# A mixture of experts whose weights arrive in three transfers of 2 MB a round, each into two neighbouring slots

## The diff under test

Two neighbouring slots become one pair with one semaphore. One transfer loads a whole matrix of an expert (2 MB) into a pair; each partition still receives runs of 8 KB, now two in a transfer. A load waits until TensorE has used both slots of the pair (`o + 1 - 6` where it was `o - 6`), and ScalarE's wait for either slot is a wait for the pair's transfer. The splits and the matmuls stay as they are, slot by slot.

```diff
--- before
+++ after
@@ the slots of the weights and their semaphores @@
         MS = 6
-        m_raw = [place(f"m_raw{c}", o_raw + c * CHUNK, [P, CHUNK]) for c in range(MS)]
+        m_pair = [place(f"m_pair{c}", o_raw + 2 * c * CHUNK, [P, 2, CHUNK]) for c in range(MS // 2)]
+        m_raw = [m_pair[c // 2][:, c % 2, :] for c in range(MS)]
...
-        m_in = [sem(f"m_in{c}") for c in range(MS)]
-        GATE_C, UP_C, DOWN_C = 0, 2, 4
+        m_in = [sem(f"m_in{c}") for c in range(MS // 2)]
...
-        def load_expert(sp, e, c, s):
-            which, part = c // 2, c % 2
+        def load_expert(sp, e, which, j):
             name = ("w_exp_gate_2", "w_exp_up_2", "w_exp_down_2")[which]
-            rows, cols = (4, DE) if which < 2 else (2, D)
-            first = e if isinstance(e, int) else None
-            rows_of = slice(part * rows * P, (part + 1) * rows * P)
-            w = IN[name][0][first:first + 1, rows_of, :] if first is not None else IN[name][0][bass.ds(e, 1), rows_of, :]
-            sp.dma_start(m_raw[s][:], w.rearrange("e (p k) n -> p (e k n)", p=P)).then_inc(m_in[s], 16)
+            w = IN[name][0][e:e + 1, :, :] if isinstance(e, int) else IN[name][0][bass.ds(e, 1), :, :]
+            k = 4 if which < 2 else 2
+            sp.dma_start(m_pair[j][:].rearrange("p a (k n) -> p a k n", k=k),
+                         w.rearrange("e (a p k) n -> p (e a) k n", a=2, p=P, k=k)).then_inc(m_in[j], 16)
@@ SyncE, the first loads @@
-                for s, (e, c) in enumerate(((0, GATE_C), (0, GATE_C + 1), (0, UP_C), (0, UP_C + 1), (1, GATE_C), (1, GATE_C + 1))):
-                    load_expert(sp, e, c, s)
+                for j, (e, which) in enumerate(((0, 0), (0, 1), (1, 0))):
+                    load_expert(sp, e, which, j)
@@ SyncE, the loads of a round (the first round, the extra rounds and the last load likewise) @@
-                def load(e, c, b, o):
-                    sp.wait_ge(m_used, seen(b, o - 6))
-                    load_expert(sp, e, c, o % MS)
+                def load(e, which, b, o):
+                    sp.wait_ge(m_used, seen(b, o + 1 - 6))
+                    load_expert(sp, e, which, (o % MS) // 2)
...
                 def round_of(b, e, before):
-                    for i in range(2):
-                        load(e, GATE_C + i, b, i - 2)
-                    for i in range(2):
-                        load(e, UP_C + i, b, i)
-                    for i in range(2):
-                        load(before, DOWN_C + i, b, 2 + i)
+                    load(e, 0, b, -2)
+                    load(e, 1, b, 0)
+                    load(before, 2, b, 2)
@@ ScalarE, the high parts (once in the phase before, once in the rounds) @@
                 def high(b, o, landed):
                     s = o % MS
-                    act.wait_ge(m_in[s], landed)
+                    act.wait_ge(m_in[s // 2], landed)
                     nc.scalar.activation(m_hi[s][:], m_raw[s][:], ACT.Copy).then_inc(m_split, 1)
```

More of the change, by code:

```diff
@@ L2614, in _ @@
                         s = d // 2
-                        act.wait_ge(m_in[s], 16)
+                        act.wait_ge(m_in[s // 2], 16)
                         nc.scalar.activation(m_hi[s][:], m_raw[s][:], ACT.Copy).then_inc(m_split, 1)
@@ L2662, in _ @@
             def _(sp):
-                def load(e, c, b, o):
-                    sp.wait_ge(m_used, seen(b, o - 6))
-                    load_expert(sp, e, c, o % MS)
+                def load(e, which, b, o):
+                    sp.wait_ge(m_used, seen(b, o + 1 - 6))
+                    load_expert(sp, e, which, (o % MS) // 2)
                 def first_round():
-                    for i in range(2):
-                        load(1, UP_C + i, 1, i)
-                    for i in range(2):
-                        load(0, DOWN_C + i, 1, 2 + i)
+                    load(1, 1, 1, 0)
+                    load(0, 2, 1, 2)
                 def round_of(b, e, before):
-                    for i in range(2):
-                        load(e, GATE_C + i, b, i - 2)
-                    for i in range(2):
-                        load(e, UP_C + i, b, i)
-                    for i in range(2):
-                        load(before, DOWN_C + i, b, 2 + i)
+                    load(e, 0, b, -2)
+                    load(e, 1, b, 0)
+                    load(before, 2, b, 2)
                 def over_expert(b):
@@ L2690, in _ @@
                         e = over_expert(b)
[L2691 to L2694, removed]
+                        load(e, 0, b, -2)
+                        load(e, 1, b, 0)
                         before = sp.value_load(table[0:1, bass.ds(b + (T_L - NE), 1)], min_val=0, max_val=NE - 1)
-                        for i in range(2):
-                            load(before, DOWN_C + i, b, 2 + i)
+                        load(before, 2, b, 2)
                 final = sp.value_load(table[0:1, bass.ds(n + (T_L - NE), 1)], min_val=0, max_val=NE - 1)
-                for i in range(2):
-                    load(final, DOWN_C + i, n, i - 2)
+                load(final, 2, n, -2)
                 sp.dma_start(mod_g2[:], mod_hold[:, 2 * D:]).then_inc(mod_in, 16)
```

## The program it belongs to

```python
D_MODEL, SEQ, N_EXPERTS, TOP_K, D_EXPERT, MOE_BLOCK = 1024, 512, 32, 2, 512, 128

def hierarchical_moe(h, w_rg, b_rg, w_re, b_re, w1, w3, w2):
    ...
    def expert_block(args):
        xb, e = args
        return jnp.dot(jax.nn.silu(jnp.dot(xb, w1[e])) * jnp.dot(xb, w3[e]), w2[e])

    y_pad = lax.map(expert_block, (h_pad, block_e)).reshape(P, D)
    ...
    return jnp.sum(y_assign * weights[:, :, None], axis=1)
```

## The kernel as it stood

| what | value |
|---|---|
| time, median of 3 runs | 2047.64 us (2043.73 to 2048.58) |
| the profiled execution | 2040.65 us, its span 2038.8 us |
| mean granted TensorE clock over the span | 0.974 |
| 1700 to 1800 us, in the mixture: TensorE busy | 100.00 us of 100 |
| the same stretch: VectorE, ScalarE busy | 91.44 us, 81.24 us |
| the same stretch: granted clock, DMA busy share, rate | 1.00, 1.00, 375 GB/s |
| 1500 to 1900 us: ScalarE waiting for gate, up, down weights | 41.6, 17.8, 8.3 us (longest 2.5 us) |
| 1500 to 1900 us: DMA busy share | 0.99 to 1.00 |

### Its profile

The page is one execution under the profiler, slowest core; times in us unless marked ns, Lnnn a source line. Parts: engine busy times, 40 slices in busy tenths (PEclk is TensorE's granted clock), DMA queues, the critical chain, the costliest instruction groups (busy, mean ns, idle before and its releaser), DMA issues. The chain is left out here.

```text
span 2038.8 us, 24064 instructions
## 1 busy us (share of the span) xinstructions
PE 1949.3 (96%) x8922; PEld 1581.6 (78%) x8922; DVE 1347.1 (66%) x1423; ACT 895.6 (44%) x981; POOL 520.8 (26%) x266
## 2 busy tenths in 40 slices
PE   7998999999999999999999999998999999999993
PEld 5876887888888878768887786886888888888882
DVE  5539757666664568343054563747999998999994
ACT  2224324322324441231003213235888887888873
POOL 3520014000000005525562553510122222322222
PEclk8999899999999989999999999989999999999996
DMA  5311102656553322343325261332999999999994
GB/s 172 110 62 63 33 23 94 207 174 200 203 176 122 106 91 66 99 157 104 100 86 227 83 247 42 127 135 76 349 374 382 371 370 373 377 384 378 368 357 155
DMA packets 115163, 388.51 MB, mean 191 GB/s; under 512 B 21333, under 2 KB 23668, under 8 KB 88334
## 3 DMA queue, kind: packets, MB, share of 16 engines
q1 hardware_dynamic: 98656, 353.00, 48.1%
q10 hardware_dynamic: 10382, 25.42, 3.9%
q0 software_dynamic: 6048, 9.03, 1.2%
HBM read 355.06 MB, written 45.35 MB: 196 GB/s over the span
## 5 line engine op out<-in xcount | busy, mean ns | idle before, releaser
L2866 DVE TENSOR_TENSOR m_lo<-m_raw,m_hi 128x2048 fp32r<-128x2048 f32 x200 | 448.6, 2284 | 6.1 <-ACT m_hi L2794 6.0
L2794 ACT ACTIVATE m_hi<-m_raw 128x2048 fp32r<-128x2048 f32 x200 | 383.2, 1921 | 99.2 <-DMA m_raw<-in_w_exp_gate_dram 60.0
L264 PE MATMUL ps<-xhi,whi 128*128 128x512 f32 x936 | 373.9, 400 | 9.0 <-DVE xlo L459 6.1
L266 PE MATMUL ps<-xhi,wlo 128*128 128x512 f32 x936 | 366.0, 391 | 0.0
L265 PE MATMUL ps<-xlo,whi 128*128 128x512 f32 x936 | 365.7, 391 | 0.0
L241 POOL TENSOR_SCALAR whi<-raw 128x2048 fp32r<-128x2048 f32 (+1 forms) x55 | 104.2, 1895 | 861.5 <-PE ps L266 721.9
L243 POOL TENSOR_TENSOR wlo<-raw,whi 128x2048 fp32r<-128x2048 f32 (+1 forms) x55 | 254.5, 4627 | 4.6
L264 PE MATMUL ps<-m_hi,xt_hi 128*128 128x512 f32 x544 | 218.6, 402 | 2.3 <-DVE xt_lo L2871 1.2
L264 PEld LDWEIGHTS ps<-xhi,whi 128*128 128x128 f32 x936 | 176.6, 189 | 52.2 <-issue 11.0
L265 PE MATMUL ps<-m_lo,xt_hi 128*128 128x512 f32 x544 | 215.6, 396 | 0.0
L266 PE MATMUL ps<-m_hi,xt_lo 128*128 128x512 f32 x544 | 214.2, 394 | 0.0
(11 more groups left out here) (460 smaller groups left out, 3090.1 us busy)
## 6 DMA issues: line engine op xcount, KB each, us to landing
m_raw<-in_w_exp_gate_dram SPq DMA_DIRECT2D x68, 1024.0 KB, 5.2
m_raw<-in_w_exp_up_dram SPq DMA_DIRECT2D x68, 1024.0 KB, 5.2
m_raw<-in_w_exp_down_dram SPq DMA_DIRECT2D x68, 1024.0 KB, 5.0
raw<-in_w_in_dram SPq DMA_DIRECT2D x42, 1024.0 KB, 5.3
ada_w<-in_w_ada_dram ACTq DMA_DIRECT2D x48, 512.0 KB, 4.3
y_rows<-xhi SPq DMA_DIRECT2D x39, 512.0 KB, 7.3
raw<-in_w_up_dram SPq DMA_DIRECT2D x16, 1024.0 KB, 5.7
raw<-in_w_down_dram SPq DMA_DIRECT2D x16, 1024.0 KB, 5.1
```

Of the source, the lines that this page charges most:

```text
L264: nc.tensor.matmul(o, lh, rh, start=start, stop=False)
L266: return nc.tensor.matmul(o, ll, rh, start=False, stop=stop)
L2794: nc.scalar.activation(m_hi[s][:], m_raw[s][:], ACT.Copy).then_inc(m_split, 1)
L2866: nc.vector.tensor_tensor(m_lo[s][:], m_raw[s][:], m_hi[s][:].bitcast(F32), ALU.subtract).then_inc(m_low, 1)
```

## Timing with the edit

Run time went up by 6.7%.

| | before | after |
|---|---|---|
| median | 2048.11 us (4 runs) | 2184.84 us (2176.76 to 2191.07, 4 runs) |
| ratio to before, 95% interval | | 1.0674 (1.0650 to 1.0698) |
| profiled execution, span | 2038.8 us | 2174.9 us |
| mean granted clock over the span | 0.974 | 0.955 |

The kernel became 137 us slower, in the direction of the prediction but outside its range (2102 to 2166 us). The loss lies in the rounds: `xt_lo` came every 17.13 us before and every 21.21 us after (means of 33 rounds, from VectorE's timelines), and 33 x 4.08 = 135 us. First the groups of the kernel after that answer to the earlier trace rows, 1500 to 1900 us: busy us, mean ns of one, idle time before and what ended it.

What follows compares the result with a forecast made beforehand. TensorE was taken to set the pace until the gate pair's loop of 19.8 us exceeded the round by 2.7 us; 32 x 2.7 = 86 us, plus a few at start and end, gave 2136 us, between 2102 and 2166.

Steps and rivals of the forecast that it cites:

- What TensorE and the DMA did before: In the mixture before the change: TensorE busy 100%, a round 17.12 us; DMA at 0.99, ScalarE's waits at most 2.5 us.
- The loop through the gate pair: From one round's gate products to the next: the pair closes a loop of 19.8 us, 2.7 us over the present round.
- The landing of 2 MB: Load of a pair in the gate loop: 7.8 us by the nearest load of that size, against 5.2 us for 1 MB.
- The rival: Gate pair's load: 2 MB land in 5.2 us, loop 17.2 us, time near 2049 us; within 0.3% had chance 0.06.
- The passes behind the landing: After the gate pair lands: ScalarE's two high parts 3.84 us, tokens' high part 1.05, VectorE's tokens' low part 1.22.
- the sum: Gate loop: 5.6 + 7.8 + 3.84 + 1.05 + 1.22 + 0.3 = 19.8 us a round.
- The products of the gate pair: TensorE's use of both gate slots: 24 matmuls of a 17.12 us round, about 5.6 us.
- both delays: At a pair's load: first slot reloaded only when the second is used up; data count as landed only when all 2 MB have.

## Review

### Why the direction was right and the size was not

**The main cause.** The pair makes a chain from one round's gate products to the next longer than the round. TensorE must use up both slots, 2 MB must land, ScalarE must make two high parts and the tokens' high part, VectorE the tokens' low part, and only then do the next gate products begin. A round was 17.1 us before; between 1450 and 1900 us of the kernel after it took 21.5 us on average: 7.9 landing, 6.0 splits, 7.5 gate products. Of the 4.4 us, 3.0 are the chain at the full clock (20.1 us, with products of 6.2 us as measured where the clock stayed at 1.00) and 1.4 the slower clock that TensorE was granted after its pause, the 2.8 us of a round, on average, in which it waited for the tokens' low part. Over 32 rounds that is 97 + 44 = 141 us, beside the 137 us measured.

**What TensorE and the DMA did before: right.** The forecast said that TensorE sets the pace and that the waits for the DMA end before it runs dry. Before, TensorE was busy for all of the 400 us from 1500 to 1900 us, as forecast. After the change it is busy for 346.5 of them, and the DMA engines, which looked just as full, fall from a share of 0.99 to 0.79.

**The loop through the gate pair: right.** With the gate weights alone put back to two transfers of 1 MB the kernel took 2078.18 us (1.0125 of before), with up and down still in pairs. With all pairs kept and only the tokens' split moved ahead of the gate weights it took 2097.1 us. Both cut the loop from one round's gate products to the next, one at the load, one behind it.

**The landing of 2 MB: right.** It was put at 7.8 us by a single load of that size elsewhere in the program, and the loads of the pairs landed in 7.8 to 7.9 us at the median. The rival, that 2 MB might land in the 5.2 us of 1 MB, fell with these landings alone. The passes behind the landing came out at 6.0 us against 6.1 in the sum. The Trainium skill ("DMA: Bandwidth & Descriptors", section "Rules for kernel authors") asks for transfers of at least 1 MiB over 128 partitions for the highest bandwidth; both versions keep to that, so by that rule the larger transfer had little to win. The traces agree: 376 GB/s at a DMA share of 0.99 with 1 MB and 299 GB/s at a share of 0.79 with 2 MB are both about 380 GB/s for a full share. The rate fell because loads now wait for slots: for 49 of the 400 us no weight load was under way (worked out from the issues and landings).

**The products of the gate pair, put at 5.6 us: wrong.** This is the step that failed. The sum gave 19.8 us a round, 2.7 us over the old one, and 2136 us. It took the gate products, a third of a round's matmuls, at the pace of a TensorE that never pauses, though the same sum says that TensorE will pause for 2.7 us in every round. From the end of the tokens' split to the next load the trace shows 6.2 us where the clock held, against 5.9 with the 0.3 us allowed for issue and semaphores, and 7.5 us on average, because in fifteen of twenty-one rounds the granted clock was at 0.5 for some or all of the 6 us behind the pause. The slower clock is 1.4 of the 1.6 us that were missing. With the pause filled by eleven matmuls that serve nothing, the clock went back to 1.00, this part to 6.2 us in every round, and the time to 2150.75 us: without the slower clock the loop is 20.5 us, near the 19.8 us of the forecast, and the time lies inside the forecast range. The page "TensorE: Matmul & The Clock Gate" of the Trainium skill (Part 1, "What's actually happening") says that the array's clock is throttled by default and released by activity; the trace agrees, 0.50 after an idle stretch of 2.8 us and 1.00 from about 6 us later in one round. The forecast had neither a term nor a rival for the clock, and so its upper end, 2166 us, lay below the result.

**Release or landing: both.** With all six loads of 1 MB again, the kernel took 2061.41 us (1.0057) when ScalarE still waited for both loads of a matrix together, and 2084.25 us (1.0183) when both were still issued only after TensorE had used both slots. The prediction named both delays and priced them together, as one landing of 2 MB. Each by itself costs a small part of the 137 us, 13 and 35 us, and the two together cost far more than their sum.

### What to carry to other kernels

When transfers are merged, follow the buffer round its whole circle: last use, issue, landing, every pass that must come before the next use, and the uses; set that sum against the round, since every microsecond above it is paid in every round. Where the sum says that TensorE will pause in every round, reckon with matmuls at half clock behind the pause; here they were about a third of the loss. If the larger transfer must stay, take from the circle what does not depend on it: the tokens split ahead of the weights brought back 88 of 137 us.

### What the runs showed of the hardware

The clock after a pause did not go by the length of the pause alone. After 2.68 us of waiting from 1698.5 us it stayed at 1.00; after 2.35 us from 1762.9 us it was 0.74 on average over the next 6 us; after 2.82 us from 1718.4 us it was 0.50 for about 6 us. Over the 21 rounds it held after six pauses of 2.40 to 2.68 us, was at half for a part of the 6 us after nine of 2.35 to 2.81 us, and for most or all of them after six of 2.82 to 3.93 us. With 11 matmuls in the pause, and about 0.6 us of it left, it was 1.00 from 1500 to 1900 us. A DMA share of 0.99 did not mean that TensorE waited for the DMA: in the same 400 us it was busy throughout. The landing of the gate pair rose from 7.94 to 8.26 us when the pause was filled; why was not tried.
